# Hybrid attention and DeltaNet block: regrouping the DeltaNet tile between VectorE, ScalarE and GpSimd, and moving its places among the fill matmuls

## Chip, cores and metric

One core of a Trainium2 chip runs the whole layer in one launch. The metric is the device time in microseconds, the median of several runs. TensorE (PE), VectorE (DVE), ScalarE (ACT), GpSimd (POOL) and SyncE (SP) run their own instruction streams and meet at semaphores.

## What is computed

`x` is (1, 1024, 1024) float32, one layer. After an RMS norm and one input projection (1024 to 6152 columns), two branches run side by side, differential attention and a gated delta rule; both are gated, projected up, summed, and projected out onto the residual. The change lies in the delta-rule branch:

```python
g = jnp.cumsum(g, axis=-1)
gamma = jnp.exp(jnp.where(tri_incl, g[..., :, None] - g[..., None, :], -jnp.inf))
a_strict = jnp.where(tri_strict, jnp.einsum('bhnid,bhnjd->bhnij', k_beta, k) * gamma, 0.0)
sol = lax.linalg.triangular_solve(a_strict + eye, rhs, left_side=True, lower=True)
a_intra = jnp.where(tri_incl, jnp.einsum('bhnid,bhnjd->bhnij', q, k) * gamma, 0.0)
...
def step(state, inp):
    u_c, w_c, qd_c, kt_c, a_c, gl_c = inp
    v_new = u_c - jnp.einsum('bhcd,bhde->bhce', w_c, state)
    o_c = jnp.einsum('bhcd,bhde->bhce', qd_c, state) + jnp.einsum('bhij,bhje->bhie', a_c, v_new)
    state = state * gl_c[..., None, None] + jnp.einsum('bhcd,bhce->bhde', kt_c, v_new)
    return state, o_c
```

## The kernel before

Everything with a 1024-wide contraction is done in three float32r passes on TensorE: each weight slab of 128 x 512 is loaded into `w_raw`, ScalarE rounds it to `w_hi` (`split_hi`), GpSimd subtracts to get `w_lo` (`split_lo`), and the passes hi·hi, lo·hi and hi·lo add up in PSUM. The stages follow one another: norm and transposes; projection and short convolution; gates; the delta rule; attention by head; merging; output projection.

The delta-rule stage handles 8 tiles of 128 tokens, 4 heads at once, so most operands are 128 x 512 (heads side by side). It has many short dependent steps, and TensorE would idle between them. So 17 tiles of the input projection are run through it as fill: a generator yields one 128 x 512 matmul at a time, 48 to a projection tile, 816 in all, and `fill_to(place)` issues fill matmuls until the count has reached `place`. A table `B_AT` gives each step of a delta-rule tile its place, counted from `B_FIRST + t * B_STEPS` with `B_STEPS` 90. ScalarE and GpSimd use the same places in `keep_up(place)`: there they do the splits and PSUM evictions that the fill needs by then. The splits stand at the fill places that are multiples of 24.

A tile t+1 goes through these steps, the later ones interleaved with the tail of tile t:

- `state(t)`: products with the carried state S. VectorE's `rest(t)` makes the right-hand side `r_in` from it.
- `products(t+1)`: k·k into PSUM bank 4, k·q into bank 5, transposes of k and v into banks 2 and 3. ScalarE scales the transposed k and v (`scaled_k`, `scaled_v`: four operations each, a head at a time).
- `solve(t)`, `update(t)`: v_new of tile t, the state's increment (`s_mm`), and the outputs (`o_mm`). VectorE's `carried(t)` adds the increment to the decayed state Sg, which GpSimd's `carry(t)` makes.
- VectorE's `triangles(t+1)`: `u_quad`, `u_diag` and `U`, all k·k times the decay weights `gam`. Then `row_broadcasts` (15 shuffles), `first_column` and 14 calls of `column`, two dependent small operations each, which invert the 16 x 16 diagonal blocks into `v_diag`. `spread_blocks` writes them block-diagonally into V.
- `first_X(t+1)` on TensorE waits for V. Then three levels (`level_Y`, `level_X`, `level_V`, `corner_Y`, `corner_V`) build the inverse of the whole 128 x 128 triangle.
- `out_squares` (ScalarE), `out_mean` (VectorE), `out_pow` (GpSimd) and `norm_out` (VectorE) norm the output of tile t; `out_transpose(t)` and `write_y(t)` store it.

VectorE's order before is `rest`, `triangles`, `row_broadcasts`, the columns, `spread_blocks`, `intra` (the operation on `at`), `carried`, `out_mean`, `norm_out`, updates, `differences` and `decayed_q` of the next tile, and `weights` (gam times a token scalar) of the tile after. Each engine works strictly in the order of its stream. In the profile L1723 is `u_quad`, L1727 `U`, L1734 `at`, L1746 the first column, L1758 and L1760 the columns, L1767 the spread into V, L1776 `carried`, L1783 to L1787 `out_mean`, L1292 `first_X`, L1251 to L1254 `products`, L1278 the first part of `update`, L1287 `out_transpose`, L606 `split_lo`, L667 the masks of `U`, L674 `carry`.

Of the kernel before, what the change touches and what calls it, by code (L numbers as in the profile page):

```python
# [74 lines left out]
def hybrid_block(nc, x, norm_w, w_in, da_q_gain, da_k_gain, da_lambda, da_out_gain, conv_w,  # L75
                 gdn_a_log, gdn_dt_bias, gdn_norm_w, w_up_da, w_up_gdn, w_out, out):
    ctx = ExitStack()
    with ctx:
# [210 lines left out]
        kv_scaled = sig("kv_scaled", 2 * HEADS)  # L289
# [86 lines left out]
        def settle(eng):  # L376
# [4 lines left out]
        A2_ABS, A2_G, A2_DECAY, A2_ALL = 4, 24, 28, 34  # L381
# [196 lines left out]
        def _(pool):  # L578
# [90 lines left out]

            def carry(t):  # L670
# [11 lines left out]
            for t in range(-1, NT):  # L682
# [51 lines left out]
        def _(act):  # L734
# [192 lines left out]
            def scaled_k(t):  # L927
                act.wait_ge(kv_T.sem, kv_T.at(t, 1))
                if t > 1:
                    act.wait_ge(s_mm.sem, s_mm.at(t - 2))  # L930
                for h in range(HEADS):
                    act.activation(k_tail[:, t % 2, h, :], bank4(2)[:, h, :], ACT.Copy, scale=token_scalars[:, 4, t, h:h + 1])\
                        .then_inc(kv_scaled.sem, 1)

            def scaled_v(t):
                act.wait_ge(kv_T.sem, kv_T.at(t))
                if t == 1:
                    act.wait_ge(vnew_mm.sem, vnew_mm.at(0))
                elif t > 1:
                    act.wait_ge(r_ready.sem, r_ready.at(t - 1))  # L940
                for h in range(HEADS):
                    act.activation(v_in[:, h, :], bank4(3)[:, h, :], ACT.Copy, scale=token_scalars[:, 2, t, h:h + 1])\
                        .then_inc(kv_scaled.sem, 1)

# [15 lines left out]
            act.wait_ge(a2_dve.sem, A2_ALL)  # L960
            decay(0)
            load_grow(1)
            for t in range(-1, NT):
# [4 lines left out]
                if t + 1 < NT:  # L968
                    keep_up(b_place(t, "products"))
                    scaled_k(t + 1)  # L970
                if t >= 0:
                    keep_up(b_place(t, "v_new"))
                    take_v_new(t)
                if t + 1 < NT:
                    scaled_v(t + 1)
                if t >= 0:
# [120 lines left out]
        def _(pe):  # L1097
# [147 lines left out]
            def products(t):  # L1245

                k, v, q = (lambda h: conv_out[:, 4 + h, cols(t)]), (lambda h: conv_out[:, 8 + h, cols(t)]), \
                    (lambda h: conv_out[:, h, cols(t)])
                if t > 0:
# [3 lines left out]
                each_head(lambda h: pe.transpose(bank4(2)[:, h, :], k(h), ident[:, :]), kv_T)  # L1253
                each_head(lambda h: pe.transpose(bank4(3)[:, h, :], v(h), ident[:, :]), kv_T)  # L1254
# [34 lines left out]
            def first_X(t):  # L1289
                pe.wait_ge(v0_ready.sem, v0_ready.at(t))  # L1290
                pe.wait_ge(kv_scaled.sem, kv_scaled.at(t, HEADS))
                each_head(lambda h: pe.transpose(bank4(2)[:, h, :], V[:, h, :], ident[:, :]), x0_T)  # L1292

            def level_Y(t, n):

                pe.wait_ge(um_ready.sem, um_ready.at(t, n))
                if n == 1:
                    pe.wait_ge(x0_ready.sem, x0_ready.at(t))
                    pe.wait_ge(kv_scaled.sem, kv_scaled.at(t))
# [205 lines left out]
        def _(dve):  # L1505
# [194 lines left out]
            assert done[0] == A2_ALL, done[0]  # L1700
# [13 lines left out]

            def triangles(t):
# [5 lines left out]
                for q in range(4):  # L1721
                    at_q = slice(2 * BLK * q, 2 * BLK * (q + 1))
                    dve.tensor_tensor(u_quad[at_q, :, :], bank4(4)[at_q, :, at_q], gam[at_q, :, at_q], ALU.mult)\  # L1723
                        .then_inc(u_quad_ready.sem, 1)
                dve.wait_ge(u_quad_ready.sem, u_quad_ready.at(t))
                dve.tensor_scalar(u_diag[:, :, :], u_quad[:, :, 0:BLK], even_odd[:, 0:1], None, ALU.mult).then_inc(u_diag_ready.sem, 1)
                dve.tensor_tensor(U[:, :, :], bank4(4), gam[:, :, :], ALU.mult).then_inc(u_ready.sem, 1)  # L1727
# [3 lines left out]

            def intra(t):
                dve.wait_ge(kk_qk.sem, kk_qk.at(t))
                dve.tensor_tensor(at[:, t % 2, :, :], bank4(5), gam[:, :, :], ALU.mult).then_inc(at_ready.sem, 1)  # L1734
# [26 lines left out]

            def spread_blocks(t):

                dve.wait_ge(v_diag_ready.sem, v_diag_ready.at(t))
                if t > 0:
                    dve.wait_ge(vnew_mm.sem, vnew_mm.at(t - 1))
                dve.tensor_tensor(V[:, :, :].rearrange("p h (b i) -> p h b i", i=BLK),  # L1767
                                  v_diag[:, :, :].unsqueeze(2).broadcast_to([P, HEADS, N_BLK, BLK]),
                                  block_of[:, :].unsqueeze(1).unsqueeze(3).broadcast_to([P, HEADS, N_BLK, BLK]), ALU.mult)\
                    .then_inc(v0_ready.sem, 1)  # L1770
# [38 lines left out]
            weights(0)  # L1809
# [192 lines left out]
```

## Time and profile before

| what | value |
|---|---|
| median of 3 runs | 1019.81 us (1019.76 to 1021.89) |
| the profiled execution | 1021.89 us |
| its span | 1020.2 us |
| delta-rule stage | about 223 to 524 us |
| TensorE busy | 983.0 us, 96% |
| VectorE busy | 546.7 us, 54% |
| ScalarE busy | 357.7 us, 35% |
| GpSimd busy | 285.3 us, 28% |

The execution's own time is 1.7 us longer than its span, which runs from the first to the last thing recorded. Busy shares are means over stages; in the delta-rule stage the timeline of a single tile says more.

### The profile page before, as it was taken

The numbers are of one execution on the slowest core, as the hardware profiler recorded it, in microseconds if no ns is written. First come the engines' busy times: TensorE is split into PE (matmuls) and PEld (weight loads), VectorE is DVE, ScalarE is ACT, GpSimd is POOL, SyncE is SP. The second block draws the span as 40 slices with busy tenths as digits, with TensorE's granted clock in tenths as the row PEclk, the third lists the DMA queues.
The fourth block names the chain that finished last, engine by engine and source line by source line (L and its number), as shares of the span: only waits on it lengthen the run. The fifth ranks groups of instructions, "written<-read, shape, count | busy, mean of one in ns | idle before, by whom it ended". The sixth has DMA issues, their size and how long they took to land. (4 is left out here: it accounts for less than half of the span.)

```text
span 1020.2 us, 15922 instructions
## 1 busy us (share of the span) xinstructions
PE 983.0 (96%) x5355; PEld 809.7 (79%) x5355; DVE 546.7 (54%) x1394; ACT 357.7 (35%) x773; POOL 285.3 (28%) x239
## 2 busy tenths in 40 slices
PE   7999999999999999999999999999998979999998
PEld 6888888887888888888877777777776658887887
DVE  4677776656555664566344555555555556554012
ACT  5332333433332333333235444444544542211100
POOL 4242332543223223221242223223214112222221
PEclk8999999999999999999999999999999989999999
DMA  6022122121121122021111101101110012223342
GB/s 213 22 51 51 41 51 51 33 62 54 52 62 53 32 63 63 21 73 42 32 31 32 31 21 31 31 21 31 28 24 22 21 56 73 98 72 124 124 132 105
DMA packets 70893, 56.92 MB, mean 56 GB/s; under 512 B 3298, under 2 KB 61884, under 8 KB 70844
## 3 DMA queue, kind: packets, MB, share of 16 engines
q1 hardware_dynamic: 69552, 54.15, 18.4%
q10 hardware_dynamic: 1292, 2.14, 0.7%
q8 instruction: 27, 0.44, 0.2%
q14 instruction: 22, 0.18, 0.1%
HBM read 48.40 MB, written 7.88 MB: 55 GB/s over the span
## 5 line engine op out<-in xcount | busy, mean ns | idle before, releaser
L1132 PE MATMUL PS<-h_hi,w_hi 128*128 128x512 f32 x784 | 318.7, 406 | 1.8 <-DVE h_lo L1537 1.4
L606 POOL TENSOR_TENSOR w_lo<-w_raw,w_hi 128x512 fp32r<-128x512 f32 x130 | 183.9, 1415 | 476.0 <-ACT w_hi L748 475.9
L1136 PE MATMUL PS<-h_hi,w_lo 128*128 128x512 f32 x784 | 314.5, 401 | 0.0
L1134 PE MATMUL PS<-h_lo,w_hi 128*128 128x512 f32 x784 | 312.2, 398 | 0.0
L1132 PEld LDWEIGHTS PS<-h_hi,w_hi 128*128 128x128 f32 x784 | 148.2, 189 | 31.0 <-DVE h_lo L1537 2.0
L1136 PEld LDWEIGHTS PS<-h_hi,w_lo 128*128 128x128 f32 x784 | 147.9, 189 | 27.7
L1134 PEld LDWEIGHTS PS<-h_lo,w_hi 128*128 128x128 f32 x784 | 148.0, 189 | 25.5
L748 ACT ACTIVATE w_hi<-w_raw 128x512 fp32r<-128x512 f32 x130 | 81.6, 629 | 196.3 <-PE PS L1136 131.5
L716 POOL TENSOR_TENSOR at_s<-at_s,neg_half 128x1 f32<-128x1 f32 x32 | 17.6, 550 | 168.7 <-DVE at_s L1909 168.7
L1041 ACT ACTIVATE prob<-PS,nm,r_qk 128x128 f32<-128x128 f32 (+7 forms) x64 | 52.6, 827 | 18.1 <-DVE nm L1878 17.7
L1596 DVE SCALAR_TENSOR_TENSOR acc<-pre,cw,acc 128x1024 f32<-128x1024 f32 x36 | 57.2, 1588 | 1.3
L1132 PE MATMUL PS<-y_hi,w_hi 128*128 128x512 f32 x128 | 51.4, 401 | 1.9 <-DVE y_lo L1932 1.9
L1052 ACT ACTIVATE probT<-PS 128x128 f32<-128x128 f32 (+7 forms) x32 | 20.8, 651 | 91.1 <-PE PS L1437 91.1
L1906 DVE TENSOR_SCALAR at_s<-at_s 128x1 f32<-128x1 f32 x32 | 6.8, 214 | 84.9 <-ACT o_junk L1058 84.9
L1134 PE MATMUL PS<-y_lo,w_hi 128*128 128x512 f32 x128 | 51.5, 402 | 0.0
L1136 PE MATMUL PS<-y_hi,w_lo 128*128 128x512 f32 x128 | 51.4, 402 | 0.0
L1495 PE MATMUL PS<-w_hi,h_hi 128*128 128x512 f32 x128 | 50.0, 390 | 0.4 <-DVE zv L1962 0.4
L1496 PE MATMUL PS<-w_lo,h_hi 128*128 128x512 f32 x128 | 49.9, 390 | 0.0
L1497 PE MATMUL PS<-w_hi,h_lo 128*128 128x512 f32 x128 | 49.8, 389 | 0.0
L1979 DVE TENSOR_TENSOR out_sb<-PS,x_res 128x512 f32<-128x512 f32 x16 | 10.8, 692 | 72.3 <-PE PS L1497 72.3
L1874 DVE TENSOR_REDUCE mx<-PS 128x1 f32<-128x128 f32 (+7 forms) x64 | 45.3, 749 | 4.4 <-PE PS L1417 4.4
L1442 PEld LDWEIGHTS PS<-v_tok,probT 128*128 128x128 f32 x288 | 35.3, 191 | 11.0 <-ACT probT L1052 10.2
(243 smaller groups left out, 1456.8 us busy)
## 6 DMA issues: line engine op xcount, KB each, us to landing
w_raw<-in_w_in SPq DMA_DIRECT2D x98, 256.0 KB, 2.8
x_in<-in_x SPq DMA_DIRECT2D x8, 512.0 KB, 8.1
w_raw<-in_w_out SPq DMA_DIRECT2D x16, 256.0 KB, 3.2
x_res<-in_x SPq DMA_DIRECT2D x8, 512.0 KB, 4.2
out<-out_sb SPq DMA_DIRECT2D x16, 256.0 KB, 2.1
gate_dram<-gate_st SPq DMA_DIRECT2D x7, 512.0 KB, 2.9
gate_a<-gate_dram SPq DMA_DIRECT2D x7, 512.0 KB, 4.1
grow<-g_dram ACTq DMA_DIRECT2D x8, 256.0 KB, 3.3
```

Source lines behind the costliest of these rows:

```text
L606: pool.tensor_tensor(w_lo[:, b, :], w_raw[:, b, :], w_hi[:, b, :].bitcast(F32), ALU.subtract)\
L748: act.activation(w_hi[:, b, :], w_raw[:, b, :], ACT.Copy).then_inc(w_hi_ready.sem, 1)
L1041: act.activation(prob[:, m, 0:n], banks(2 + 2 * m)[:, 0:n], ACT.Exp, bias=nm[:, m:m + 1], scale=r_qk[:, 0, t, m:m + 1], accum_out=l_sum[:, ...
L1132: pe.matmul(dst, w, hi, start=first, stop=False)
L1134: pe.matmul(dst, w, lo, start=False, stop=False)
L1136: mm = pe.matmul(dst, lo_w, hi, start=False, stop=last)
L1442: mm = pe.matmul(PS[:, 6, 0:P], probT[:, k, :], v_tok[:, k, :], start=(k == 0), stop=(k == t))
L1495: pe.matmul(PS[:, t, :], h_hi[:, k, toks], w_hi[:, b, :], start=(k == 0), stop=False)
L1496: pe.matmul(PS[:, t, :], h_hi[:, k, toks], w_lo[:, b, :], start=False, stop=False)
L1497: mm = pe.matmul(PS[:, t, :], h_lo[:, k, toks], w_hi[:, b, :], start=False, stop=(k == NK - 1))
L1596: ins = dve.scalar_tensor_tensor(out=acc[:, :], in0=src, scalar=cw[:, tap:tap + 1], in1=acc[:, :], op0=ALU.mult, op1=ALU.add)
L1874: dve.reduce_max(mx[:, m:m + 1], banks(2 + 2 * m)[:, 0:n], AX.X).then_inc(c_mx.sem, 1)
```

## The change

VectorE takes over both scalings, as one wide operation each (`scaled_rows`), and `weights` moves to directly after `rest`. `at` is made inside `triangles`, `carried` comes ahead of the columns, `out_mean` between columns 10 and 11. `spread_blocks` goes to GpSimd as four operations, one a head. `products` does its transposes first. The places change: the stage's origin `B_FIRST` from 122 to 96, `first_X` and what follows it 6 earlier in its tile, and the last tile's `out_transpose` loses its exception.

```diff
-        kv_scaled = sig("kv_scaled", 2 * HEADS)
+        kv_scaled = sig("kv_scaled", 2)
...
-        B_FIRST, B_STEPS = 122, 90
-        B_AT = {"state": 0, "products": 5, "v_new": 8, "update": 14, "X": 52, "Y4": 57, "X4": 62, "V4": 66, "out": 66,
-                "Y5": 70, "X5": 75, "V5": 79, "Y6": 83, "V6": 87}
+        B_FIRST, B_STEPS = 96, 90
+        B_AT = {"state": 0, "products": 5, "v_new": 8, "update": 14, "X": 46, "Y4": 51, "X4": 56, "V4": 60, "out": 60,
+                "Y5": 64, "X5": 69, "V5": 73, "Y6": 77, "V6": 81}
+        OUT_AT = 11
...
-            if t == NT - 1 and what == "out":
-                return B_FIRST + t * B_STEPS + B_AT["X"]
...
+            def spread_blocks(t):
+                pool.wait_ge(v_diag_ready.sem, v_diag_ready.at(t))
+                if t > 0:
+                    pool.wait_ge(vnew_mm.sem, vnew_mm.at(t - 1))
+                for h in range(HEADS):
+                    ins = pool.tensor_tensor(V[:, h, :].rearrange("p (b i) -> p b i", i=BLK),
+                                             v_diag[:, h, :].unsqueeze(1).broadcast_to([P, N_BLK, BLK]),
+                                             block_of[:, :].unsqueeze(2).broadcast_to([P, N_BLK, BLK]), ALU.mult)
+                ins.then_inc(v0_ready.sem, 1)
...
                 if t >= 0:
-                    keep_up(b_place(t, "X") + 2)
+                    keep_up(b_place(t, "X") - 12)
                     out_pow(t)
                 if t + 1 < NT:
+                    keep_up(b_place(t, "X") - 4)
+                    spread_blocks(t + 1)
                     keep_up(b_place(t, "Y4"))
                     level_mask(t + 1, 1)
...
-            def scaled_k(t):
...
-            act.wait_ge(a2_dve.sem, A2_ALL)
             decay(0)
...
+                each_head(lambda h: pe.transpose(bank4(2)[:, h, :], k(h), ident[:, :]), kv_T)
+                each_head(lambda h: pe.transpose(bank4(3)[:, h, :], v(h), ident[:, :]), kv_T)
                 if t > 0:
                     pe.wait_ge(v_ready.sem, v_ready.at(t - 1))
                 each_head(lambda h: pe.matmul(bank4(4)[:, h, :], k(h), k(h), start=True, stop=True), kk_qk)
                 each_head(lambda h: pe.matmul(bank4(5)[:, h, :], k(h), q(h), start=True, stop=True), kk_qk)
-                each_head(lambda h: pe.transpose(bank4(2)[:, h, :], k(h), ident[:, :]), kv_T)
-                each_head(lambda h: pe.transpose(bank4(3)[:, h, :], v(h), ident[:, :]), kv_T)
...
+            def scaled_rows(t):
+                dve.wait_ge(kv_T.sem, kv_T.at(t, 1))
+                dve.tensor_tensor(k_tail[:, t % 2, :, :], bank4(2), wide(4, t), ALU.mult).then_inc(kv_scaled.sem, 1)
+                dve.wait_ge(kv_T.sem, kv_T.at(t))
...
+                dve.tensor_tensor(v_in[:, :, :], bank4(3), wide(2, t), ALU.mult).then_inc(kv_scaled.sem, 1)
...
             for t in range(-1, NT):
                 if t > 0:
                     rest(t)
                 if t + 1 < NT:
+                    weights(t + 1)
+                    scaled_rows(t + 1)
                     triangles(t + 1)
                     row_broadcasts(t + 1)
-                    first_column(t + 1)
-                    for k in range(1, BLK - 1):
-                        column(t + 1, k)
-                    spread_blocks(t + 1)
-                    intra(t + 1)
                 if 0 <= t < NT - 1:
                     carried(t)
+                if t + 1 < NT:
+                    first_column(t + 1)
+                    for k in range(1, OUT_AT):
+                        column(t + 1, k)
                 if t >= 0:
                     out_mean(t)
+                if t + 1 < NT:
+                    for k in range(OUT_AT, BLK - 1):
+                        column(t + 1, k)
+                if t >= 0:
                     norm_out(t)
...
-                if t + 2 < NT:
-                    weights(t + 2)
```

## Rows read from the trace of the kernel before

**Rows 1.** The page: its head and the first line of busy time.
```profile
span 1020.2 us, 15922 instructions
...
PE 983.0 (96%) x5355; PEld 809.7 (79%) x5355; DVE 546.7 (54%) x1394; ACT 357.7 (35%) x773; POOL 285.3 (28%) x239
```

**Rows 2.** TensorE's waits, 219 to 526 us: for whom, us in total, times, longest.
```profile
PE PS L1287 <- DVE on_b L1793: 1.3, 1, 1.3
```

**Rows 3.** Timeline, TensorE, one tile: start us, us, what, count.
```profile
332.42 1.05 PE L1251 MATMUL PS<-conv_out 128*128 128x128 f32 x8
...
334.20 0.60 PE L1253 MATMUL PS<-ident,conv_out 128*128 128x128 f32 x4
334.64 0.60 PE L1254 MATMUL PS<-ident,conv_out 128*128 128x128 f32 x4
...
338.03 1.05 PE L1278 MATMUL PS<-v_new,k_tail 128*128 128x128 f32 x8
...
347.10 0.39 PE L1132 MATMUL PS<-h_hi,w_hi 128*128 128x512 f32 x1
...
348.47 0.60 PE L1292 MATMUL PS<-ident,V 128*128 128x128 f32 x4
```

**Rows 4.** Timeline, VectorE, the same tile.
```profile
330.63 1.13 DVE L1708 SCALAR_TENSOR_TENSOR r_in<-PS,token_scalars,v_in 128x128 f32<-128x128 f32 x4 [2.80 <-PE PS L1260]
333.56 1.24 DVE L1723 TENSOR_TENSOR u_quad<-PS,gam 32x128 f32<-32x128 f32 x4 [1.81 <-issue]
...
337.65 0.16 DVE L1746 COPY v_diag<-unit 128x4 f32<-128x4 f32 x1
...
347.40 0.69 DVE L1767 TENSOR_TENSOR V<-v_diag,block_of 128x512 f32<-128x512 f32 x1
348.01 0.69 DVE L1734 TENSOR_TENSOR at<-PS,gam 128x512 f32<-128x512 f32 x1
...
349.20 0.16 DVE L1783 TENSOR_TENSOR o_ms<-o_ss,token_scalars 128x4 f32<-128x4 f32 x1
...
349.59 0.17 DVE L1787 TENSOR_SCALAR o_ms<-o_ms 128x4 f32<-128x4 f32 x1
```

**Rows 5.** Timeline, VectorE, the columns of the next tile.
```profile
372.36 0.16 DVE L1746 COPY v_diag<-unit 128x4 f32<-128x4 f32 x1
...
376.52 1.27 DVE L1758 TENSOR_TENSOR outer<-u_row,v_diag 128x24 f32<-128x24 f32 x1
...
380.11 0.69 DVE L1767 TENSOR_TENSOR V<-v_diag,block_of 128x512 f32<-128x512 f32 x1
```

**Rows 6.** Timeline, GpSimd, beside rows 5.
```profile
376.47 1.29 POOL L606 TENSOR_TENSOR w_lo<-w_raw,w_hi 128x512 fp32r<-128x512 f32 x1 [4.57 <-ACT w_hi L748]
```

**Rows 7.** GpSimd's groups by form: count, then busy us and mean ns.
```profile
L667 POOL TENSOR_TENSOR um<-U,masks 128x512 f32<-128x512 f32 x16 | 20.6, 1288 | 28.7 <-DVE U L1727 21.7 <-PE PS L1302 7.1
L716 POOL TENSOR_TENSOR at_s<-at_s,neg_half 128x1 f32<-128x1 f32 x32 | 17.6, 550 | 168.7 <-DVE at_s L1909 168.7
...
L674 POOL TENSOR_TENSOR Sg<-S,egl 128x512 f32<-128x512 f32 x7 | 7.8, 1112 | 0.0
```

**Rows 8.** Timeline, VectorE and TensorE, the first tile.
```profile
231.23 0.69 DVE L1713 TENSOR_TENSOR gam<-gam,token_scalars 128x512 f32<-128x512 f32 x1 [0.77 <-ACT gam L891]
...
245.48 0.69 DVE L1767 TENSOR_TENSOR V<-v_diag,block_of 128x512 f32<-128x512 f32 x1
...
246.23 0.66 PE L1292 MATMUL PS<-ident,V 128*128 128x128 f32 x4 [0.81 <-DVE V L1767]
```

**Rows 9.** Timeline, TensorE, then stretches with busy us by engine and PEclk.
```profile
835.16 0.33 PE L1380 MATMUL PS<-ident,on_a 128*128 128x128 f32 x1 [1.97 <-DVE on_a L1911]
837.41 0.51 PE L1132 MATMUL PS<-y_hi,w_hi 128*128 128x512 f32 x1 [1.93 <-DVE y_lo L1932]
...
838.00:840.00 2.00, 2.00 (x6) 1.51 (x6) 2.00 (x4) 2.00 (x5) 0.00 (x0) 0.50 0.98 331
840.00:842.00 2.00, 2.00 (x8) 1.58 (x7) 2.00 (x5) 2.00 (x5) 0.00 (x0) 0.72 1.03 361
```

More of the change, by code:

```diff
@@ L378, in settle @@
             eng.sem_inc(passed.sem, 1)
-        A2_ABS, A2_G, A2_DECAY, A2_ALL = 4, 24, 28, 34
+        A2_ABS, A2_G, A2_DECAY = 4, 24, 28
         N_CONSTS, N_UNITS = 11, 5
@@ L925, in take_corner @@
                                ACT.Copy, scale=-1.0).then_inc(v_ready.sem, 1)
-            def scaled_k(t):
[L928 to L943, printed above, removed]
             def take_v_new(t):
@@ L967, in _ @@
                         decay_row(t + 1)
[L968 to L971, printed above, removed]
                     keep_up(b_place(t, "v_new"))
                     take_v_new(t)
-                if t + 1 < NT:
-                    scaled_v(t + 1)
-                if t >= 0:
                     keep_up(b_place(t, "update"))
@@ L1290, in first_X @@
                 pe.wait_ge(v0_ready.sem, v0_ready.at(t))
-                pe.wait_ge(kv_scaled.sem, kv_scaled.at(t, HEADS))
+                pe.wait_ge(kv_scaled.sem, kv_scaled.at(t))
                 each_head(lambda h: pe.transpose(bank4(2)[:, h, :], V[:, h, :], ident[:, :]), x0_T)
@@ L1298, in level_Y @@
                     pe.wait_ge(x0_ready.sem, x0_ready.at(t))
-                    pe.wait_ge(kv_scaled.sem, kv_scaled.at(t))
                 else:
@@ L1699, in _ @@
             link(dve.tensor_tensor(T[4], L[1], T[1], ALU.mult))
-            assert done[0] == A2_ALL, done[0]
             def rest(t):
@@ L1713, in weights @@
                 dve.tensor_tensor(gam[:, :, :], gam[:, :, :], wide(1, t), ALU.mult).then_inc(gm_ready.sem, 1)
+            def scaled_rows(t):
+                dve.wait_ge(kv_T.sem, kv_T.at(t, 1))
+                dve.tensor_tensor(k_tail[:, t % 2, :, :], bank4(2), wide(4, t), ALU.mult).then_inc(kv_scaled.sem, 1)
+                dve.wait_ge(kv_T.sem, kv_T.at(t))
+                if t == 1:
+                    dve.wait_ge(vnew_mm.sem, vnew_mm.at(0))
+                elif t > 1:
+                    dve.wait_ge(r_ready.sem, r_ready.at(t - 1))
+                dve.tensor_tensor(v_in[:, :, :], bank4(3), wide(2, t), ALU.mult).then_inc(kv_scaled.sem, 1)
             def triangles(t):
@@ L1722, in triangles @@
                     at_q = slice(2 * BLK * q, 2 * BLK * (q + 1))
-                    dve.tensor_tensor(u_quad[at_q, :, :], bank4(4)[at_q, :, at_q], gam[at_q, :, at_q], ALU.mult)\
-                        .then_inc(u_quad_ready.sem, 1)
+                    dve.tensor_tensor(u_quad[at_q, :, :], bank4(4)[at_q, :, at_q], gam[at_q, :, at_q], ALU.mult)                        .then_inc(u_quad_ready.sem, 1)
+                dve.tensor_tensor(U[:, :, :], bank4(4), gam[:, :, :], ALU.mult).then_inc(u_ready.sem, 1)
                 dve.wait_ge(u_quad_ready.sem, u_quad_ready.at(t))
                 dve.tensor_scalar(u_diag[:, :, :], u_quad[:, :, 0:BLK], even_odd[:, 0:1], None, ALU.mult).then_inc(u_diag_ready.sem, 1)
-                dve.tensor_tensor(U[:, :, :], bank4(4), gam[:, :, :], ALU.mult).then_inc(u_ready.sem, 1)
+                dve.wait_ge(kk_qk.sem, kk_qk.at(t))
+                dve.tensor_tensor(at[:, t % 2, :, :], bank4(5), gam[:, :, :], ALU.mult).then_inc(at_ready.sem, 1)
                 dve.wait_ge(u_diag_ready.sem, u_diag_ready.at(t, 1))
@@ L1730, in triangles @@
                                          in1=u_diag[:, :, :], op0=ALU.mult, op1=ALU.add).then_inc(u_diag_ready.sem, 1)
-            def intra(t):
-                dve.wait_ge(kk_qk.sem, kk_qk.at(t))
-                dve.tensor_tensor(at[:, t % 2, :, :], bank4(5), gam[:, :, :], ALU.mult).then_inc(at_ready.sem, 1)
             def row_broadcasts(t):
@@ L1760, in column @@
                 dve.tensor_tensor(v_diag[:, :, k + 1:BLK], v_diag[:, :, k + 1:BLK], tmp, ALU.subtract).then_inc(v_diag_ready.sem, 1)
[L1762 to L1770, printed above, removed]
             def carried(t):
@@ L1807, in decayed_q @@
                 dve.tensor_tensor(qd[:, :, :], conv_out[:, 0:4, t * P:(t + 1) * P], qd[:, :, :], ALU.mult).then_inc(qd_ready.sem, 1)
-            weights(0)
             for t in range(-1, NT):
```

## Prediction

> **What bounds the kernel now.** I read the page first: the span is 1020.2 us and TensorE is busy for 983.0 us of it [rows 1]. An edit that leaves TensorE's work alone can therefore move the time only through what TensorE waits for, and through its clock. The diff adds and removes no matmul: it regroups sixteen of them and changes where the others stand among the fill steps. So the next view is TensorE's list of waits in the delta-rule stage, from 219 to 526 us. It is nearly empty: 1.3 us before the last output transpose [rows 2], 0.8 us for V ahead of the first `first_X` (shown below), and two small ones at the stage's end and inside that the diff doesn't touch. The stage can give back about 2 us and no more. What it can lose depends on how near the other engines are to being late. For that I read the timeline of one tile, TensorE beside VectorE.
>
> Let P be the start of `products(t+1)` on TensorE, 332.42 in the tile shown. `first_X`, the first matmul that needs the solved diagonal blocks V, starts at 348.47, which is P+16.05 [rows 3]. VectorE starts the triangles at P+1.14, ends its shuffles and starts the columns at P+5.23, and starts the spread into V at P+14.98, with 0.69 us to run, so V is ready at P+15.67 [rows 4]. TensorE arrives 0.4 us later. The columns of that tile took 9.75 us (337.65 to 347.40), those of the next 7.75 us (372.36 to 380.11) [rows 4, 5]. The difference is VectorE operations held up by GpSimd: one of 24 columns takes 1.27 us beside 0.18 for its like, and ends just as a GpSimd subtraction started at 376.47 does [rows 5, 6]. Each held operation costs 1.1 us. Seven chains follow the first one, and in five of them V is ready near P+13.7, 2.4 us before it is needed. That is all the slack there is.
>
> The Trainium skill (SBUF — State Buffer, Who interferes with whom) says that a VectorE instruction with two SBUF inputs contends with a GpSimd instruction that reads SBUF, and that the loser blocks fully. The trace agrees (1.27 us for 0.18).
>
> **Part 1, the place of `first_X`.** It moves from 52 to 46 fill steps after `state`. Six fill steps are 1.37 us (347.10 to 348.47) [rows 3], so TensorE now asks for V at P+14.68.
>
> **Part 2, `products`.** The eight transposes of k and v go ahead of the k·k products. Each four take 0.44 us (334.20 to 334.64) [rows 3], so VectorE gets k·k 0.88 us later. Cost on V's chain: +0.88.
>
> **Part 3, `weights` and the two scalings come to VectorE.** They leave ScalarE (eight small operations a tile), which TensorE doesn't wait for in this stage; I count no gain. On VectorE each costs what a 512-column operation costs there, 0.6 us from start to start (347.40 to 348.01, each 0.69 long) [rows 4]. After `rest` ends near P-0.7 (330.63 and 1.13 us) [rows 4], `weights` ends near P-0.1. The scaling of k waits for the first four transposes, which end at P+0.60, and both scalings are through at P+1.9, while k·k comes at P+2.02. They are hidden by that wait, with 0.1 us left; without the reordering of part 2 they would cost 1.2 us.
>
> **Part 4, `at` and `carried` move ahead of the columns.** `at` +0.60 us and `carried` +0.60 us, both on V's chain. `carried` doesn't wait: its matmuls start at P+5.61 (338.03) and four need 0.44 us, while the shuffles now end at P+6.7.
>
> **Part 5, `out_mean` goes between columns 10 and 11.** Three dependent small operations, 349.20 to 349.76: +0.56 us [rows 4].
>
> **Part 6, `spread_blocks` goes to GpSimd.** It was one operation of 0.69 us; it becomes four of 128 columns. No such operation is in the trace. The nearest are the masks, 1.29 us for 512 columns, and Sg, 1.11 us [rows 7]. A quarter of Sg four times is 1.1 us, the lower bound. One column of `pow` takes 0.55 us [rows 7]; four times that is 2.2 us, the upper bound, since it is hard to see a plain multiply at more than that. I take 1.6: the masks' 1.29 and some 0.1 for each of three more instructions. In front of it on GpSimd's queue stand `out_pow`, which now waits for `out_mean` in the midst of the columns, and every weight split up to four steps before `first_X`.
>
> By the Trainium skill (GPSIMD Reference, Elementwise — side-by-side cycle accounting) GpSimd needs about 2.6 cycles an element at 1.2 GHz where VectorE needs one. An estimate from that page for 4 x 128 columns is 1.1 us before what each instruction costs to begin, which speaks against this move; with it the sum would be 0.5 us a tile less than with my 1.6.
>
> **The sum of one tile.** V's spread starts 0.88 + 0.60 + 0.60 + 0.56 = 2.64 us later. With one held operation it started at P+5.23+7.75 = P+12.98; now P+15.62, and V is ready at P+17.2 with TensorE there at P+14.68: a wait of 2.5 us. GpSimd's splits fall at fill places that are multiples of 24. With the stage's origin at 96 and 90 steps a tile, the seven tiles have them at 24, 30, 12+36, 18+42, 24, 30, 12+36 after `state`. Four tiles have one held operation: 4 x 2.5 = 10.0. Two have three (a late split, then the mask right behind it, then another split), as the tile shown has: 2 x (2.5 + 2.1) = 9.2. One has a split just ahead of the spread on GpSimd itself: 2.5 + 0.8 = 3.3. Sum 22.5 us. The waits don't hide one another: VectorE's chain starts anew from each `products`.
>
> **The first tile.** `first_X(0)` stood at place 84 and stands at 52. Before, VectorE finished the scalars it needs at 230.46 (231.23 less 0.77 of waiting for `gam`), and started the spread at 245.48; TensorE waited 0.81 us and started at 246.23 [rows 8]. Now `gam` is there in time, three operations of 0.60 us follow the scalars, and the triangles start 0.3 us later than they did (230.46 + 3 x 0.6 for 231.23 + 0.73); `at` adds 0.6; TensorE has stopped by then, so two fewer operations are held, -2.2. Spread from 244.2, V at 245.8. TensorE is at place 52 32 steps of 0.23 us earlier than 245.4, at 238.0. The wait is 7.8 us for 0.8: +7.0.
>
> **The end.** `out_transpose` of the last tile moves back from place 52 to 60 after its `state`, and `out_pow` goes ahead of two splits. The 1.3 us wait [rows 2] goes: -1.3.
>
> **The clock.** The granted clock falls after TensorE has had little to do. Ahead of the merge stage it waited 1.97 and 1.93 us with 0.33 us of work between, and then ran at 0.50 for 838 to 840 us and at 0.72 for the two after [rows 9]: 1.0 + 0.56 = 1.6 us lost, the level of 1.2 GHz where 2.4 is the full one. The 0.81 us wait of the first tile cost no clock. In between there is no clean row for one wait of 2.5 us. I take a fall for the first tile and the three longest waits, 4 x 1.6 = 6.4; the bounds are one fall (1.6) and eight (12.8).
>
> Total: 22.5 + 7.0 - 1.3 + 6.4 = +34.6 us. The profiled execution itself took 1021.89 us, 1.7 more than its span, which makes 1056.5; it was the slowest of the three, 2.1 above the median of 1019.81, to which I add the same: 1054.4.
>
> **Rivals.**
> *Each GpSimd piece is dear* (0.10). If a piece costs 0.9 us or more, because the 16-column rows of `v_diag` are read badly, V is 2 us later in eight tiles: +16, and the other clock falls with it, +6: 1076. For it: nothing here shows such a pattern on GpSimd. Against: the masks and Sg run at an even 2 to 2.5 ns a column with broadcasts.
> *The chain is mostly absorbed* (0.06). If the held operations vanish, since a stopped TensorE makes no new splits, and the spread takes 1.1, the wait in a tile is 2.5 - 1.1 - 0.5 = 0.9 us: 7 x 0.9 + 7.0 - 1.3 + 1.6, about 1033. Against: the splits are triggered by places well before the stop.
> *Not slower* (0.04). The last tile's output transpose gives back 1.3 us [rows 2], and that is the whole effect: 1018.5. It decides only if V is ready by P+14.68 in every tile, so only if 2.5 us a tile and 7 us in the first are not there. What speaks for it is that ScalarE is freed of 2.3 us a tile; but no wait of TensorE in this stage names those operations.
>
> **How the numbers follow.** The forecast has 0.80. Its low end takes the spread at 1.1 (-4), one clock fall (-5) and one held operation less in half of the tiles (-4): 1041. Its high end takes the spread at 2.2 (+5), eight falls (+6) and a held operation more in each (+8): 1074. The range of 1038 to 1076 goes a little beyond both, towards the rivals, and leaves out less than 2 in 10. The bound of what can be told from no change is 0.2%, about 2 us. Slower by more than that has 0.94 (0.80 + 0.10 + most of 0.06), faster 0.03, within it 0.03.
>
> **What would show it.** A new wait of `first_X` for the GpSimd line of the spread, first in TensorE's list, 8 times, 7 to 8 us in the first tile and 2.5 to 4.6 in the others; the wait for `on_b` gone; the period of a tile at 37 to 39 us for 34.7; granted clock under 1 after the longest waits; u_quad starting at P+2.0. I am wrong if the spread's four operations take well off 1.6 us, if the columns aren't held where I place the splits, or if TensorE waits at another line, such as a fill step for a w_lo that was queued on GpSimd behind `out_pow` or the spread.

## The result: 4.3% slower

| | before | changed |
|---|---|---|
| median | 1020.61 us (1019.76 to 1021.89, 4 runs) | 1064.31 us (1060.49 to 1068.61, 4 runs) |
| profiled execution | 1021.89 us | 1065.67 us |
| span | 1020.2 us | 1063.9 us |

The ratio is 1.0429, 95% interval 1.0385 to 1.0471. The forecast was 1054.4 us, 34.6 more than before; the change cost 43.7.

The page of the changed kernel, its head, first line of busy time and granted clock (before: [rows 1]):

```profile
span 1063.9 us, 15891 instructions
...
PE 995.8 (94%) x5355; PEld 818.3 (77%) x5355; DVE 545.5 (51%) x1402; ACT 341.3 (32%) x709; POOL 297.3 (28%) x271
...
PEclk9999999998899999998999999999999999999999
```

TensorE has its 5355 matmuls still. They were busy 12.8 us longer, the span grew by 43.7, and three slices of the clock show 8 where their neighbours show 9. The list of TensorE's waits in the stage (215 to 575 us) tells where the rest is:

```profile
PE PS L1279 <- POOL V L676: 33.0, 8, 8.4
PE PS L1360 <- ACT qk_raw L813: 0.8, 1, 0.8
```

`first_X` (L1279 now) waits in all 8 tiles for the spread, which is on GpSimd (L676). The wait for `on_b` [rows 2] is gone. The eight, from TensorE's timeline (the wait is in brackets):

```profile
244.08 1.11 PE L1279 MATMUL PS<-ident,V 128*128 128x128 f32 x4 [8.39 <-POOL V L676]
284.84 1.12 PE L1279 MATMUL PS<-ident,V 128*128 128x128 f32 x4 [5.57 <-POOL V L676]
326.92 0.65 PE L1279 MATMUL PS<-ident,V 128*128 128x128 f32 x4 [2.93 <-POOL V L676]
367.18 0.66 PE L1279 MATMUL PS<-ident,V 128*128 128x128 f32 x4 [3.66 <-POOL V L676]
405.56 0.66 PE L1279 MATMUL PS<-ident,V 128*128 128x128 f32 x4 [3.39 <-POOL V L676]
444.51 0.66 PE L1279 MATMUL PS<-ident,V 128*128 128x128 f32 x4 [2.39 <-POOL V L676]
482.97 1.12 PE L1279 MATMUL PS<-ident,V 128*128 128x128 f32 x4 [3.47 <-POOL V L676]
525.20 0.66 PE L1279 MATMUL PS<-ident,V 128*128 128x128 f32 x4 [3.16 <-POOL V L676]
```

Where those four matmuls took 1.1 us and not 0.66, the clock was at its lower level. The stretches around some of the waits (busy us by engine, then PEclk):

```profile
284.00:288.00 4.00, 3.16 (x11) 2.68 (x11) 0.02 (x1) 1.67 (x3) 0.79 (x3) 0.50 0.00 0
288.00:292.00 4.00, 4.00 (x16) 3.52 (x15) 0.00 (x0) 0.43 (x2) 2.54 (x2) 0.50 0.28 65
368.00:372.00 4.00, 4.00 (x28) 3.57 (x26) 0.09 (x1) 1.40 (x3) 1.29 (x1) 1.00 0.00 0
486.00:490.00 4.00, 4.00 (x16) 3.49 (x14) 0.00 (x0) 1.02 (x2) 1.28 (x1) 0.50 0.01 4
```

From the wait of 5.57 us on the clock stood at 0.50 for more than 8 us, with TensorE fully busy: 16 matmuls in 4 us where the stretch at full clock has 28. I went through the stage in stretches of 1 us and added up (1 - PEclk) times TensorE's busy time. There were six falls, in or right behind the waits of 8.39, 5.57, 2.93, 3.39, 3.47 and 3.16 us, which cost 2.65, 4.46, 1.70, 1.71, 4.39 and 1.70 us: 16.6 us. The kernel before had none in this stage.

The same sum for every kernel of this study, from its profiled execution. The stage runs from the start of the first `products` to the transposes of the next stage; what is left after the three terms is TensorE's own work. The clock's column belongs to that one execution: v_in_late's was the slowest of its four runs, old_order's the fastest.

| kernel | stage | waits for V | other waits | clock | what is left |
|---|---|---|---|---|---|
| before | 301.7 | 0.8 | 2.3 | 0 | 298.6 |
| changed | 348.7 | 33.0 | 0.8 | 16.6 | 298.3 |
| fill_wait | 333.3 | 6.9 and the added matmuls | 0.8 | 0 | |
| spread_dve | 333.0 | 26.3 | 0.8 | 6.8 | 299.1 |
| places_back | 323.6 | 18.2 | 2.1 | 4.1 | 299.2 |
| v_in_late | 342.6 | 30.5 | 0.8 | 12.6 | 298.7 |
| places_only | 314.1 | 9.6 | 3.5 | 1.9 | 299.1 |
| spread_only | 312.1 | 8.6 | 2.3 | 1.7 | 299.5 |
| old_order | 332.1 | 26.3 | 0.8 | 5.9 | 299.1 |
| two_waits | 299.4 | 0.4 | 1.0 | 0 | 298.0 |
| spread_early | 302.5 | 1.3 | 2.3 | 0 | 298.9 |
| scaled_only | 308.1 | 3.8 | 3.4 | 1.7 | 299.2 |
| three_back | 309.0 | 7.3 | 2.1 | 0 | 299.6 |
| splits_behind | 333.8 | 28.9 | 0.8 | 4.9 | 299.2 |

TensorE's own work is the same to 1.6 us in all of them, so waits and clock explain the stage: 47.0 us longer, of which 30.7 are waits and 16.6 the clock. What lies ahead of the stage (which began at 220.8 us and not at 223.3) and behind it gave 3 us back; over the 14 kernels the start varies by 3.0 us and what lies behind by 3.6.

### The profile page after: what moved, and what is told of

Same layout as the page of the kernel before. It is cut to its first block and busy times, and to the rows that moved or that the text cites. A ratio compares the mean times of both kernels' runs of the same rounds, so it can differ in the third digit from the quotient of the medians.

```text
span 1063.9 us, 15891 instructions
## 1 busy us (share of the span) xinstructions
PE 995.8 (94%) x5355; PEld 818.3 (77%) x5355; DVE 545.5 (51%) x1402; ACT 341.3 (32%) x709; POOL 297.3 (28%) x271
## 5 line engine op out<-in xcount | busy, mean ns | idle before, releaser
L1119 PE MATMUL PS<-h_hi,w_hi 128*128 128x512 f32 x784 | 322.9, 412 | 2.1 <-DVE h_lo L1523 1.7
L1780 DVE TENSOR_TENSOR X<-X,PS 128x256 f32<-128x256 f32 x16 | 6.7, 421 | 86.7 <-PE PS L1297 86.7
```

The source lines that it names most:

```text
L1119: pe.matmul(dst, w, hi, start=first, stop=False)
```

## The experiments

Medians of 4 to 12 runs. Ratios are to the kernel before, run on the same chip in each case (1021.1 to 1021.5 us).

**fill_wait: is the slow clock a result of the waits?** The changed kernel, with matmuls that nothing uses in the time of each wait.

```diff
-                pe.wait_ge(v0_ready.sem, v0_ready.at(t))
                 pe.wait_ge(kv_scaled.sem, kv_scaled.at(t))
+                for n in range({0: 34, 1: 22}.get(t, 10)):
+                    pe.matmul(bank4(2)[:, n % HEADS, :], ident[:, :], ident[:, :], start=True, stop=True)
+                pe.wait_ge(v0_ready.sem, v0_ready.at(t))
```

> The changed kernel with extra TensorE work ahead of the wait for V: 34, 22 and 6 times 10 multiplications of the identity into bank 2, some 7.5, 4.9 and 2.2 us, a little less than the waits measured there (8.4, 5.6, 2.4 to 3.7). Nothing that follows waits longer for it. Theory: of the 47 us that the delta-rule stage grew, 31 are the wait for V and 16 are work done at half clock after it. The wait stays, filled with useless work, and the clock stays at full: stage shorter by 16 us, about 1048 us, granted clock 1.00 through the stage. Rival (the low clock hardly matters, since VectorE's chain is late anyway and hides it): no change, within 2 us of 1064.

1054.07 us, ratio 1.0322 [1.0295, 1.0350]. Four stretches of its profile, around waits at which the changed kernel's clock fell:

```profile
236.00:256.00 20.00, 19.19 (x141) 17.68 (x141) 7.76 (x33) 2.65 (x7) 5.35 (x7) 1.00 0.10 27
280.00:290.00 10.00, 9.33 (x65) 8.35 (x64) 2.80 (x10) 2.43 (x5) 4.68 (x7) 1.00 0.10 26
322.00:332.00 10.00, 10.00 (x66) 8.86 (x66) 2.12 (x6) 2.27 (x5) 2.59 (x2) 1.00 0.11 28
478.00:488.00 10.00, 10.00 (x64) 8.18 (x64) 3.25 (x8) 3.24 (x8) 1.03 (x1) 1.00 0.11 28
```

The clock stays at 1.00 through the stage, and the stage is 15.4 us shorter, near the 16.6 of the clock's term. V is as late as it was: the added matmuls only stand where TensorE stood still. The whole kernel gained 10.2 us, less than the stage did, because what follows the stage took 3.5 us more here. The time is 6 us above the 1048 expected, but the clock is shown to be a price of TensorE's standing still, and a second cost beside the waits.

**spread_dve, places_back, v_in_late: the changed kernel with one part undone.** First, the spread is again VectorE's single operation.

```diff
-                    keep_up(b_place(t, "X") - 4)
-                    spread_blocks(t + 1)
...
                     for k in range(OUT_AT, BLK - 1):
                         column(t + 1, k)
+                    spread_blocks(t + 1)
```

> The changed kernel with the spread into V back on VectorE as one operation behind the last column, all else as changed. Theory: four GpSimd operations take 1.48 us and one VectorE operation 0.69, so V comes 0.8 us earlier in each of the 8 tiles, and also 0.1 for the hand-over; where a weight split stands in front of the spread on GpSimd a few tenths more. Waits for V 33 down to 25 or 26, and one or two of the six clock falls go: 1051 to 1057. Rival (GpSimd's move matters in more than its length, by queueing behind out_pow and the splits): waits down to 20 or less, under 1050.

1051.75 us, ratio 1.0305 [1.0271, 1.0339]; the waits for V are 26.3 us. As expected: of the 33.0 us, 6.7 come from the spread. Three of the six clock falls went too, one more than expected.

Second, the table of places, `B_FIRST` and the exception for the last output are those of before.

```diff
-        B_FIRST, B_STEPS = 96, 90
-        B_AT = {"state": 0, "products": 5, "v_new": 8, "update": 14, "X": 46, "Y4": 51, "X4": 56, "V4": 60, "out": 60,
+        B_FIRST, B_STEPS = 122, 90
+        B_AT = {"state": 0, "products": 5, "v_new": 8, "update": 14, "X": 52, "Y4": 57, "X4": 62, "V4": 66, "out": 66,
```

> The changed kernel with the table of places of before (origin 122, first_X at 52, the exception for the last output transpose), all else as changed. Theory: V is ready at the same time after products, and TensorE asks for it 1.37 us later in seven tiles and 7.3 us later in the first, so the waits fall from 33 to about 16, of which 4.2 in tile 1; falls of the clock from six to one or two: 1035 to 1040. Rival (V's chain is driven by the fill, as the splits that hold VectorE come with it): the waits fall by less than 10 us, 1048 or more.

1043.55 us, ratio 1.0221 [1.0195, 1.0248]. The waits are 18.2 us, so the places cost 14.8 us of waits, the largest single part. This missed by 3.5 us: the wait of the second tile stayed at 5.27 us, the clock still cost 4.1, and the wait for `on_b` came back with 1.3.

That second tile had waited 5.57 us where the others wait about 3. VectorE's timeline in the changed kernel says why:

```profile
265.06 0.69 DVE L1702 TENSOR_TENSOR k_tail<-PS,token_scalars 128x512 f32<-128x512 f32 x1 [5.50 <-PE PS L1236]
268.94 0.69 DVE L1708 TENSOR_TENSOR v_in<-PS,token_scalars 128x512 f32<-128x512 f32 x1 [3.19 <-PE PS L1260]
```

Between the two scalings VectorE stands for 3.19 us and waits for L1260, the `solve` of tile 0, which reads `v_in` (there is no `r_in` before tile 1). The wait for `vnew_mm` is in the code of both kernels. Before, ScalarE had it, behind its own `take_v_new`, which waits for the same products, and no step of the inversion stood behind it. Now `u_quad` and the whole inversion do. Third, then, only this scaling moves, behind the shuffles:

```diff
+                if t != 1:
+                    scaled_v(t)
+
+            def scaled_v(t):
                 dve.wait_ge(kv_T.sem, kv_T.at(t))
...
                     row_broadcasts(t + 1)
+                    if t + 1 == 1:
+                        scaled_v(1)
```

> The changed kernel with the scaling of v for tile 1 alone moved behind the shuffles. In that tile it waits for the solve of tile 0, which still reads v_in, and VectorE stands 3.2 us in front of the triangles; the other tiles have no such wait. Theory: the triangles of tile 1 start at P+2.0 as elsewhere, and its wait for V falls from 5.6 to about 3.0 us, with a clock fall of at most 4.4 us less: 1057 to 1061. Rival (k.k comes late enough to cover it): no change, the wait stays above 5.

1058.86 us, ratio 1.0359 [1.0329, 1.0389]. `first_X` of that tile:

```profile
283.98 0.66 PE L1279 MATMUL PS<-ident,V 128*128 128x128 f32 x4 [3.00 <-POOL V L676]
```

3.00 us for 5.57: shown for the wait. These four matmuls ran at full clock, but a fall came right behind them, for 1.7 us where the changed kernel lost 4.46 there.

**old_order: the order on VectorE.** The changed kernel with `at`, `carried` and `out_mean` behind the columns, and `out_pow` behind the spread.

```diff
-                if 0 <= t < NT - 1:
-                    carried(t)
                 if t + 1 < NT:
                     first_column(t + 1)
-                    for k in range(1, OUT_AT):
+                    for k in range(1, BLK - 1):
                         column(t + 1, k)
+                    intra(t + 1)
+                if 0 <= t < NT - 1:
+                    carried(t)
                 if t >= 0:
                     out_mean(t)
-                if t + 1 < NT:
-                    for k in range(OUT_AT, BLK - 1):
-                        column(t + 1, k)
```

> The changed kernel with the operation on at, carried and out_mean behind the columns again (and GpSimd's out_pow behind its spread). Theory: V comes 0.60 us earlier in the first tile and 1.76 in the seven others, so the waits for V fall from 33 to about 20 us, and the clock costs 4 to 9 us instead of 16: 1040 to 1046. Rival (they were hidden, the chain waits for splits on GpSimd): less than 5 us gained.

1054.19 us, ratio 1.0323 [1.0302, 1.0345]: a miss by 8 us or more. The waits are 26.3 us. V came 0.6 to 1.0 us earlier in six of the seven later tiles and 1.75 in one, where 1.76 was expected in each. Rows of one tile, VectorE beside GpSimd, give one reason, and the last two another (the first row is the like operation in the kernel before):

```profile
335.74 0.28 DVE L1729 SCALAR_TENSOR_TENSOR u_diag<-u_quad,even_odd,u_diag 128x64 f32<-128x64 f32 x1
...
386.80 1.25 DVE L1723 SCALAR_TENSOR_TENSOR u_diag<-u_quad,even_odd,u_diag 128x64 f32<-128x64 f32 x1
...
386.69 1.29 POOL L667 TENSOR_TENSOR um<-U,masks 128x512 f32<-128x512 f32 x1 [5.15 <-DVE U L1719]
...
397.38 1.27 POOL L606 TENSOR_TENSOR w_lo<-w_raw,w_hi 128x512 fp32r<-128x512 f32 x1 [3.61 <-ACT w_hi L761]
398.61 1.49 POOL L676 TENSOR_TENSOR V<-v_diag,block_of 128x128 f32<-128x128 f32 x4
```

The change makes `U` ahead of the first `u_diag` and not behind it, so GpSimd's mask can start before the second `u_diag` does and holds it: 1.25 us here, 0.28 in the kernel before. In the changed kernel `at` stands in that place:

```profile
391.36 0.68 DVE L1723 TENSOR_TENSOR at<-PS,gam 128x512 f32<-128x512 f32 x1
391.96 0.77 DVE L1725 SCALAR_TENSOR_TENSOR u_diag<-u_quad,even_odd,u_diag 128x64 f32<-128x64 f32 x1
...
391.36 1.29 POOL L667 TENSOR_TENSOR um<-U,masks 128x512 f32<-128x512 f32 x1 [5.16 <-DVE U L1719]
```

`at` reads PSUM and runs its normal 0.68 us beside the mask, which runs from 391.36 to 392.65; `u_diag` is held for the remaining 0.5. So taking `at` out gives back almost nothing in the four tiles in which the mask meets this `u_diag`; in the two where it meets the first column instead (348.66 and 507.17 us) the columns did start 1.2 us earlier, which is `at` and `carried` in full. That `at` isn't held agrees with the Trainium skill (SBUF — State Buffer, Who interferes with whom), by which a VectorE instruction with at most one SBUF input outside the two-port modes doesn't contend with GpSimd. The second reason, in this tile alone: V is earlier, and now meets a weight split that runs ahead of the spread on GpSimd; the last product of columns ended at 397.45, the spread began at 398.61. In the two tiles with a late split a third is that the earlier columns ran into one more GpSimd operation: without `out_mean` they took 9.8 and 9.7 us, with it 9.6 and 9.1.

**places_only, spread_only, scaled_only: one part alone on the kernel before.** The places first; the edit is that of places_back, reversed.

> The kernel before with only the table of places of the change (origin 96, first_X at 46, no exception for the last output transpose). Theory: V is ready at P+13.7 in five of seven tiles, ahead of the P+14.7 at which TensorE now asks, and at P+15.7 in two: waits of 0.8 us each. The first tile waits some 7 us. The wait for on_b at the end goes (-1.3), one clock fall comes (+2.7): 1028 to 1033. Rival (the places alone make most of the loss, as each tile's fill ahead of first_X shrinks): waits in all tiles, 1040 or more.

1033.74 us, ratio 1.0126 [1.0104, 1.0148], a little over the range. The first tile pays most of it, with the one clock fall behind it:

```profile
244.16 1.11 PE L1290 MATMUL PS<-ident,V 128*128 128x128 f32 x4 [7.06 <-DVE V L1765]
```

`B_FIRST` (26) and the new place of `first_X` (6) bring `first_X(0)` 32 fill steps nearer to scalars that the gate stage delivers no earlier. With the old VectorE order the other tiles wait 2.5 us in sum. Not foreseen were two waits of level V for `update_X` on VectorE (2.3 us in sum), since the levels are earlier too. The wait for `on_b` shrank to 0.5 us and didn't go.

Then the spread alone on GpSimd:

```diff
+                if t + 1 < NT:
+                    keep_up(b_place(t, "X") - 4)
+                    spread_blocks(t + 1)
                 if t >= 0:
                     keep_up(b_place(t, "X") + 2)
                     out_pow(t)
```

> The kernel before with only the spread moved to GpSimd, behind the splits up to four places before first_X and ahead of out_pow. Theory: V is ready 0.8 us later; five of the seven tiles have 2.4 us of slack and show nothing, two have 0.4 and wait 0.5 each, the first waits 1.6 instead of 0.8: 1022 to 1023. Rival (GpSimd and VectorE lock each other out around it): waits of 1 us and more in most tiles, 1027 or more.

1030.49 us, ratio 1.0087 [1.0065, 1.0108]. The rival's time was right, waits of 8.6 us and a clock fall, but not its reason: the columns took what they take in the kernel before to 0.2 us in all eight tiles, so nothing more was locked out. The longest wait, on GpSimd, VectorE and TensorE:

```profile
423.55 1.26 POOL L606 TENSOR_TENSOR w_lo<-w_raw,w_hi 128x512 fp32r<-128x512 f32 x1 [4.66 <-ACT w_hi L762]
424.77 1.48 POOL L676 TENSOR_TENSOR V<-v_diag,block_of 128x128 f32<-128x128 f32 x4
...
420.18 0.17 DVE L1774 TENSOR_TENSOR v_diag<-v_diag,outer 128x4 f32<-128x4 f32 x1
...
426.30 0.65 PE L1306 MATMUL PS<-ident,V 128*128 128x128 f32 x4 [2.71 <-POOL V L676]
```

`v_diag` was finished at 420.35. GpSimd was told to keep up with the splits first, waited for one that wasn't there yet, did it, and began the spread 4.4 us after its input was ready. The spread itself takes 1.48 us.

The scalings on VectorE with the transposes first, and nothing else:

```diff
+                    weights(t + 1)
+                    scaled_rows(t + 1)
                     triangles(t + 1)
```

> The kernel before with only the scalings of k and v and weights on VectorE behind rest, and the transposes first in products. Theory: V comes 0.9 us later in a tile, inside the slack of five tiles, 0.4 us over it in two; tile 1 stands in front of its triangles until the solve of tile 0, 4 us late and 1.4 over the slack; the first tile waits 2.0 instead of 0.8. Waits for V 4 us for 0.8: 1023.5 to 1025.5. Rival (VectorE's new work is on the chain everywhere): waits in all tiles, 1030 or more.

1026.39 us, ratio 1.0046 [1.0029, 1.0063], just over the range. The waits for V are 3.8 us, 2.54 of them in the second tile, the one found above, with a clock fall of 1.7 us behind it. TensorE also waited 0.99 us for a `w_lo` in the first tile.

**spread_early: the same engine, another place in its queue.** As spread_only, with one number changed.

```diff
-                    keep_up(b_place(t, "X") - 4)
+                    keep_up(b_place(t, "X") - 14)
                     spread_blocks(t + 1)
```

> The kernel with only the spread on GpSimd, and there queued ahead of the weight splits of the last fourteen fill places before first_X instead of the last four. Theory: what made that kernel 9 us slower is a split that stands in front of the spread and can start only when TensorE has passed its place, up to 2.7 us too late; without it only the 0.8 us of the operations' length is left, seen in the first tile and the two long ones: waits for V of 8.6 fall to 2.5 to 3.5, 1023 to 1025. Rival (the four GpSimd operations are slow or locked out in themselves): waits stay above 6, 1028 or more.

1021.72 us (10 runs), ratio 1.0003 [0.9993, 1.0013]. Better than expected: waits of 1.3 us in place of 8.6. Moving the spread to GpSimd costs the kernel before nothing that can be told apart from no change, and what spread_only lost it lost to the queue.

**three_back: what is left of the change without places, spread and the second tile's `v_in`.** It keeps the scalings, `at`, `carried` and `out_mean` where the change has them.

```diff
-        B_FIRST, B_STEPS = 96, 90
+        B_FIRST, B_STEPS = 122, 90
...
-                    keep_up(b_place(t, "X") - 4)
-                    spread_blocks(t + 1)
...
+                    if t + 1 == 1:
+                        scaled_v(1)
```

> The changed kernel with three things undone together: the table of places, the spread (on VectorE, one operation), and the wait in front of tile 1's triangles. Theory: each took its own piece of the same wait for V, so little of it is left, 7 to 9 us of 33, and at most one clock fall of 1.7 us: 1027 to 1031. Rival (the pieces overlap, so that what each alone gave back, 21, 13 and 5 us, is counted twice): 1035 or more.

1028.55 us, ratio 1.0073 [1.0056, 1.0090], waits of 7.3 us, none over 2.1, and no clock fall. As expected.

**splits_behind: the queue in the changed kernel.** One number again.

```diff
                 if t + 1 < NT:
-                    keep_up(b_place(t, "X") - 4)
+                    keep_up(b_place(t, "X") - 12)
                     spread_blocks(t + 1)
```

> The changed kernel whole, but GpSimd is given its splits of w_lo up to twelve places ahead of the update instead of four places, so a split that is due between the two stands behind the spread of V's blocks in its queue. Theory (order in GpSimd's queue is a term of its own): in the changed kernel this split runs against the last column of three tiles (the outer products that took 1.18 us instead of about 0.17 us) and stands ahead of the spread. Those three waits for V get about 1.0 to 1.2 us shorter, the others stay, so the stage's waits for V go from 33.0 us to 29.5 to 30 us; the clock's loss stays between 10 and 17 us; 1057 to 1063 us against 1064.3 us. Rival: the split then runs against another operation of the same chain, or TensorE waits for w_lo instead; the waits stay at 32 to 33.5 us in sum, and the time within 2 us of the changed kernel's.

1055.26 us (1054.08 to 1055.54), ratio 1.0333 [1.0315, 1.0351]: 9 us less than the changed kernel, and below the range I gave. The three waits that the theory named, in the same order as above:

```profile
364.16 0.66 PE L1279 MATMUL PS<-ident,V 128*128 128x128 f32 x4 [2.63 <-POOL V L676]
401.52 0.65 PE L1279 MATMUL PS<-ident,V 128*128 128x128 f32 x4 [2.37 <-POOL V L676]
...
514.48 0.66 PE L1279 MATMUL PS<-ident,V 128*128 128x128 f32 x4 [2.13 <-POOL V L676]
...
244.20 1.48 POOL L676 TENSOR_TENSOR V<-v_diag,block_of 128x128 f32<-128x128 f32 x4 [7.16 <-DVE v_diag L1752]
245.63 1.27 POOL L606 TENSOR_TENSOR w_lo<-w_raw,w_hi 128x512 fp32r<-128x512 f32 x1
```

They were 3.66, 3.39 and 3.16: each is 1.02 or 1.03 us less, and the other four after the first tile are the same to 0.02. The waits' sum, 28.9, is below my 29.5 because the first tile's is 0.95 shorter too. It has a split at place 48, which the new bound of 40 sets behind the spread as well (the last two rows); in the changed kernel it ran from 235.83 us, against a column that took 1.15 us. I had overlooked that one. The rest is clock: two falls for 4.9 us where I had let it stay at 10 or more.

**two_waits: the useful part of the change.** The kernel before, with its own two waits taken away: the last output norm goes ahead of the splits, and `decay(0)` ahead of a wait that it doesn't need.

```diff
-                    keep_up(b_place(t, "X") + 2)
+                    keep_up(b_place(t, "X") + (2 if t < NT - 1 else -30))
                     out_pow(t)
...
-            act.wait_ge(a2_dve.sem, A2_ALL)
             decay(0)
             load_grow(1)
+            act.wait_ge(a2_dve.sem, A2_ALL)
```

> The kernel before with two small edits: ScalarE makes the first gam without waiting for the last token scalar, and GpSimd does the last tile's out_pow ahead of the splits that stand in front of it. Theory: the two waits of TensorE that the delta-rule stage has, 0.8 us for V in the first tile and 1.3 us for on_b in the last, go: 1018.5, 2.0 us under the kernel before, ratio 0.998. Rival (the next wait takes their place): no change within 0.5 us.

1018.87 us against 1021.50 (12 and 17 runs), ratio 0.9970 [0.9960, 0.9980]: 0.3% faster than the kernel before, and faster than the changed one. The wait for `on_b` is gone and that for V is 0.4 us.

## Why the prediction held, and where it missed

The direction and the mechanism came out as forecast: V late in every tile, `first_X` waiting for the spread first in the list, the first tile worst. The sizes, term by term:

- **The seven later tiles: 22.5 forecast, 24.6 measured.** The tile without a mishap fits well. In the one whose `products` begin at 427.26 us (P), V is ready at P+17.19 for a forecast P+17.2, and the wait is 2.39 for 2.5. `u_quad` starts at P+2.02, as said, so weights and scalings do hide behind the transposes there.

```profile
427.26 0.60 PE L1236 MATMUL PS<-ident,conv_out 128*128 128x128 f32 x4
...
429.28 1.24 DVE L1718 TENSOR_TENSOR u_quad<-PS,gam 32x128 f32<-32x128 f32 x4
...
442.97 1.48 POOL L676 TENSOR_TENSOR V<-v_diag,block_of 128x128 f32<-128x128 f32 x4 [0.51 <-DVE v_diag L1752]
```

- **Inside that sum three steps failed.** The scaling of `v_in` isn't hidden in every tile: in the second it waits 3.19 us for `solve`, and v_in_late took 2.6 us off the wait. Part 3 of the prediction costed the instruction but not the semaphore ahead of it, though the wait for `vnew_mm` can be read in the code. And the two tiles put at 4.6 us, with three held operations each, took 3.7 and 3.2: only two operations of columns were held for long in each, a first (1.4 us) and a last one (1.2 us), since their early split ended as the columns began. And a split can meet the triangles, which the prediction took to be free of held operations: in the tile that begins at 464.63 us, put at 2.5 us, it held the first `u_diag` for 1.31 us, and the wait was 3.47; in the one at 309.12 us it held the second for 1.07 us, and the wait was 2.93.

```profile
468.50 1.29 POOL L606 TENSOR_TENSOR w_lo<-w_raw,w_hi 128x512 fp32r<-128x512 f32 x1 [9.28 <-ACT w_hi L761]
468.53 1.31 DVE L1721 TENSOR_SCALAR u_diag<-u_quad,even_odd 128x64 f32<-128x64 f32 x1
```

  The misses partly cancelled, which was luck.
- **`at` and `carried` at 0.60 us each came out where nothing else was held:** in the tiles that begin at 348.66 and 507.17 us the columns started at P+7.3, as reckoned. In the two with P+7.7 (387.30 and 427.26) the mask also held the second `u_diag`, by 0.5 us, which was not foreseen. There `at` stands in time that would be lost anyway (old_order), but that follows only once `U` has moved ahead. The columns made up for it, with 8.0 us including `out_mean` in the tile at 427.26 where 8.3 were reckoned.
- **The spread: 1.6 forecast, 1.48 measured**, each time. The estimate of 1.1 us worked out from the Trainium skill (GPSIMD Engine Reference, Elementwise — side-by-side cycle accounting) left out what each instruction costs to begin; the measured time is 0.4 us above it for four of them. The late splits of three tiles, forecast as 0.8 us ahead of the spread in one and as a held column in two, ran against the last column in all three, at 1.0 us each (splits_behind).
- **The first tile: +7.0 forecast, +7.6 measured.** places_only shows that the places make it: a wait of 7.06 us with them alone.
- **The end: -1.3, as forecast.**
- **The clock: 6.4 forecast, 16.6 measured.** This is the term that made the difference of 9 us: it was 10.2 too small, the waits for V 2.7, and 3.3 us came back outside the stage. I had four falls of 1.6 us; there were six, and three of them cost 2.7 to 4.5 us, as the low clock lasted longer than in the one stretch that I had to go by [rows 9]. The bound of 12.8 was too low as well. fill_wait shows that the whole term hangs on TensorE's standing still. With it the period of a tile came to 37.4 to 44.7 us, for the 37 to 39 said.

Of the rivals, none took place. A GpSimd piece took 0.4 us and not 0.9. "Mostly absorbed" had a true core: a stopped TensorE does change which splits meet which operation. In the first tile one operation of the columns was held, and three in the kernel before.

The parts do not add up one by one. Undone alone, they give back 14.8 (places), 6.7 (spread), 6.7 (order) and 2.5 us (`v_in`) of waits, 30.7 in sum of the 32.2 added; made alone they cost 8.8, 7.8 and 3.0, and what remains in three_back 6.5: 26.1, with most of the scalings counted in both of the last two. One reading is that the first of them uses up the 0.4 to 2.4 us of slack and every later one pays in full; no run shows it by itself, and where GpSimd's operations meet VectorE's changes each time too.

**What stays open.** Why a wait of 3.66 us was followed by full clock while one of 2.93 us was not, and why some low stretches cost 1.7 us and others 4.4. In splits_behind the wait of 2.93 was there again, with no fall; in v_in_late the waits of 2.39 and 3.67 us, much the same as in the changed kernel, had one each. The changed kernel's runs lie 8 us apart, and the granted clock says why: its mean over the span was 0.983 in the run of 1060.49 us and 0.974 in that of 1068.61, which is 18 and 28 us of (1 - clock), idle time included. So the runs differ by as much in low clock as in time; which waits it falls at in each isn't known, as only one execution was profiled.

## What to carry to other kernels

A chain with 0.4 to 2.4 us of slack has no room for work that looks free; compute when its last operation is due before moving its consumer forward, in the first tile too, where the producers come from another stage. When an instruction moves to an engine on the critical chain, its semaphores move with it, and they can cost more than it does. And where it stands in the new engine's queue can decide everything: the same GpSimd spread cost 9 us or nothing for one constant.

## What the runs showed of the hardware

- The length of a wait alone doesn't tell whether the clock falls to 0.50 (1.2 GHz for 2.4). Falls stood in or behind waits of 1.87 us (places_back), 1.93 (spread_dve) and 2.21 (spread_only), but none behind 3.66 (changed) or 3.47 (splits_behind). Summed as 1 - PEclk, busy or not, a fall came to 1.7, 3.4 or 5.1 us in these kernels; all that followed the first tile's wait of 7 us or more had 3.4 or 5.1.
- Four GpSimd multiplications of 128 columns take 1.48 us, one of 512 takes 1.29.
- A VectorE operation that is held by GpSimd is let go as the GpSimd operation ends: `u_diag` took 1.25 or 0.77 us where it takes 0.28, by how much of the mask was left. `at`, which reads PSUM and one operand in SBUF, wasn't held: 0.68 us.
